# Moving a weight load behind the expert loads, and a token tile into plain column order

## The chip, the cores and the metric

The kernel runs on one core of a Trainium2 chip. The metric is the device time of one execution, in microseconds (us). Three executions of the kernel before took 1326.76, 1328.19 and 1329.02 us; their median is 1328.19 us.

A core has five engines that run their own instruction lists in order and meet at semaphores: TensorE (PE; its weight loads have a row of their own, PEld), VectorE (DVE), ScalarE (ACT), GpSimd (POOL) and SyncE (SP), which here does nothing but start transfers from HBM (the off-chip memory) into on-chip memory.

## The reference, cut to what matters

The program is two transformer blocks over 256 tokens of 1024 features, all in 32-bit floats. The part that the change touches is the second half of the first block: a router picks 8 of 64 experts for each token, and every expert is a small gated network.

```python
h2 = modulate(rms_norm(x, norm2_g[l]), shift2, scale2)      # 256 x 1024
scores = jax.nn.sigmoid((xt @ w_router).astype(jnp.float32))
choice = scores + router_bias
# the best 4 of 8 groups of experts, and in these the best 8 experts
_, eidx = lax.top_k(jnp.where(emask, choice, NEG), TOPK_EXPERTS)
wts = scores at eidx, divided by their sum, times 2.5
...
ye = swiglu(xt[rows], w_gate_e[e], w_up_e[e], w_down_e[e]) * wr[:, None]
...
return routed + swiglu(xt, w_gate_sh, w_up_sh, w_down_sh)   # a shared expert for all tokens
```

`swiglu(x, g, u, d)` is `(silu(x @ g) * (x @ u)) @ d`. Each of the 64 experts has three matrices of 1 MB each; the shared expert's are of the same size.

## The kernel before, in words

The 256 tokens are two blocks of 128, and `b` counts them. `h[:, b, :]` holds the normed and modulated tokens, one token on each partition. For this stage the kernel makes these things out of `h`:

- `tok_t`, the tokens turned (features on partitions), for the router and the shared expert. PE turns them by `transposes(2)` (L2000 for the instruction), whose stationary operand is `h[:, b, c:D:8]`, so every eighth column; ACT copies the result out of the PSUM banks (`tok_turned`, L1152).
- `tok`, the tokens unturned but split in two parts that PE can multiply in its faster 32-bit form: `tok[0]` is the high part, copied by ACT (`tok_high`, L1147, on the memory of `xt_hi`), and `tok[1]` the rest, subtracted by DVE (`tok_rest`, L1745, on the memory of `xt_lo`). Before the change both lie "chunk after chunk": the eight interleaved feature groups of 128 are stored one behind another, so the copy and the subtraction read `h` with a stride of eight elements, and PE reads 128 neighbouring elements as weights.

Then comes the routing. For each block PE multiplies `tok_t` with the router's weights (L2651), ACT takes the sigmoid (`scores`, L1157), and DVE finds the experts in some twenty short, dependent instructions (`route(b)`, L1719 to L1740). When both blocks are routed, PE counts how many tokens each expert has (L2659 to L2666), DVE and PE bring the experts into an order (L1753 to L1778, L2671 to L2674, L2345 to L2348), and `fill(n)` gathers the tokens of the experts: one-hot rows (`pick`) times `tok`, 8 matmuls to a fill (L2231), 56 fills in all. The first four fills stand in a row before the experts begin.

The experts run in 28 turns. One turn multiplies the gathered tokens with the gate and up matrices (L2256), turns the result, multiplies with the down matrix (L2281) and adds it to the sums of the tokens (L2293), with two fills for a later turn between. A turn has two experts, or four small ones. Their matrices come through `ring`, which holds two pairs of experts. SP loads the first two pairs (`load_gate_up`, `load_pair_down`) before the routing is known; they are always experts 63 to 60. The load of every later pair waits on `used_gu`, which PE raises at the end of the gate and up matmuls of the turn whose place in the ring it takes.

The shared expert is spread among this work to keep PE busy. Its first part stands in the middle of the routing. On PE's list the lines are:

```python
            zero_sums().then_inc(M.used_d, 1)
            pe.wait_ge(sh_in, 64)
            sh_chunks(0, 0, range(6))
            pe.wait_ge(rt_sel, 1)
```

`sh_chunks(0, 0, range(6))` is 12 matmuls (L2194) with the gate and up matrices `g_sh`. `sh_in` is raised by 16 by each of four transfers: the two matrices in `g_sh` (L629) and the two halves of the down matrix, `d_sh` (L632). The wait is for all four. `d_sh` itself is first read in turn 3. `rt_sel` is raised by DVE when both blocks are routed.

SP's transfers all stand on one queue. Its list is the order in which it starts them.

Of the kernel before, what the change touches and what calls it, by code (L numbers as in the profile page):

```python
# [28 lines left out]
ALU = mybir.AluOpType  # L29
# [98 lines left out]
def build(nc, a, out):  # L128
    ctx = ExitStack()
    with ctx:  # L130
# [299 lines left out]
        def cols(m):  # L430
# [2 lines left out]

        HALF = {k: (0 if k == 2 else 2 if k == 4 else 4 if k == 9 else 6) for k in (2, 4, 9, 11)}

        tok = [t[:, :, :].rearrange("p c t -> p (c t)").rearrange("p (b c n) -> p b c n", b=TB, c=DC)
               for t in (xt_hi, xt_lo)]

        def score(b):
            return rt[:, (12 + b) * E:(13 + b) * E]  # L440
# [11 lines left out]
        def xg_pair(n):  # L452

            return xg[:, n // 4 % 2, 2 * (n % 4):2 * (n % 4) + 2, :].rearrange("p c r -> p (c r)")

        h_chunks = h[:, :, :].rearrange("p b (n c) -> p b c n", c=DC)

        def pair_bank(c):
            return bank(c // 2)[:, c % 2 * T:(c % 2 + 1) * T]
# [28 lines left out]
        def _(sp):  # L488
# [117 lines left out]
            def load_pair_down(load, pair):  # L606

                if load >= 2:
                    sp.wait_ge(y_ps, 4 * (TURN_OF[load - 2] + 1))
                for j in range(2):  # L610
                    at_ = (4 + j) * UNIT
                    sp.dma_start(ring[:, load % 2, at_:at_ + UNIT], one_row("w_down_e", pair[j], 2))\
                        .then_inc(landed_dn[load % 2], 16)
# [13 lines left out]

            for k, n in enumerate(("w_gate_sh", "w_up_sh")):
                sp.dma_start(g_sh[:, k, :, :], a[n][0].rearrange("(p c) n -> p c n", c=DC)).then_inc(sh_in, 16)  # L629
            sp.wait_ge(in_["mods"], 512)  # L630
            for k in range(2):
                sp.dma_start(d_sh[k], a["w_down_sh"][0][k * P:(k + 1) * P, :]).then_inc(sh_in, 16)  # L632
            sp.wait_ge(M.lo_g, 2 * (G_WO + 1) + 2)
            load_gate_up(0, (E - 1, E - 2))
            load_pair_down(0, (E - 1, E - 2))
            sp.wait_ge(M.used_g, 2 * (G_WO + 1) + 2)
            load_gate_up(1, (E - 3, E - 4))
            load_pair_down(1, (E - 3, E - 4))
            sp.dma_start(final_g, a["final_g"].rearrange("(o n) -> o n", o=1).to_broadcast([P, D])).then_inc(in_["gains"], 16)
            sp.wait_ge(ordered, 1)  # L640
            for _, places, load, _, _ in TURNS[2:]:
# [157 lines left out]
        def _(act):  # L799
# [344 lines left out]
            def tok_high(b):  # L1144

                act.wait_ge(h_ready, 4 + b + 1)
                act.activation(tok[0][:, b, :, :], h_chunks[:, b, :, :], ACT.Copy).then_inc(tok_hi, 1)  # L1147

            def tok_turned(q):

                act.wait_ge(M.xt_ps, 8 + q + 1)
                act.activation(quarter(tok_t, q), quarter_bank(0, q), ACT.Copy).then_inc(M.xt_hi, 1)  # L1152
# [4 lines left out]
                act.activation(score(b), score_bank(b), ACT.Sigmoid).then_inc(rt_sc, 1)  # L1157

            act.wait_ge(M.used_g, 2 * (G_WO + 1) + 2)
            tok_turned(0)  # L1160
            tok_turned(1)
            tok_high(0)
            scores(0)
            tok_turned(2)
            tok_turned(3)
            tok_high(1)
            scores(1)
            sh_silu(0, 0)
            sparse_phase()
# [114 lines left out]
        def _(dve):  # L1284
# [415 lines left out]
            for b in range(TB):  # L1700
                roots(1, b)
                link(scaled(h[:, b, :], x[:, b, :], b, gain2))
                dve.tensor_tensor(h[:, b, :], h[:, b, :], shift2, ALU.add).then_inc(h_ready, 1)
            dve.wait_ge(in_["rbias"], 16)

            def sel01(b):
# [32 lines left out]
                link(dve.reciprocal(tot[:, 1:2], tot[:, 0:1]))  # L1739
                return dve.tensor_scalar(weight(b), sel, tot[:, 1:2], 2.5, ALU.mult, ALU.mult)  # L1740

            def tok_rest(b):

                dve.wait_ge(tok_hi, b + 1)
                dve.tensor_tensor(tok[1][:, b, :, :], h_chunks[:, b, :, :], tok[0][:, b, :, :].bitcast(F32), ALU.subtract)\  # L1745
                    .then_inc(M.xt_lo, 2)

            link(route(0))
            tok_rest(0)
            route(1).then_inc(rt_sel, 1)  # L1750
            tok_rest(1)
            dve.wait_ge(rt_pos, 1)
# [34 lines left out]
            def over():  # L1787
                dve.wait_ge(summed, N_TURN)
                for b in range(TB):
                    ins = dve.tensor_tensor(h_chunks[:, b, :, :], tok[0][:, b, :, :].bitcast(F32),  # L1790
                                            tok[1][:, b, :, :].bitcast(F32), ALU.add)
                ins.then_inc(h_again, 1)
                transposed(0, OV, 4)
                dve.wait_ge(w_back, 1)
                dve.tensor_copy(w_over, bank(4)[:, 0:P].rearrange("p (b e) -> p b e", b=TB)).then_inc(w_there, 1)
                dve.wait_ge(w_there, 1)
                gated_phase("over", weight=w_over)
                dve.wait_ge(OV.used_d, E + 1)
# [191 lines left out]
        def _(pe):  # L1990
# [226 lines left out]
            def sparse_phase():  # L2217
                def fill(n):

                    q = n // 4  # L2220
                    if n > 4:
                        pe.wait_ge(xg_sb, n - 4)
                    if n in (2, 3):
                        pe.wait_ge(xg_first, n - 1)
                    if n % 4 == 0:
                        pe.wait_ge(picked, q + 1)
                    for i in range(2):
                        c = 2 * (n % 4) + i
                        for k in range(2):
                            for b in range(TB):  # L2230
                                last = pe.matmul(fill_bank(n)[:, i * 4 * ROWS:(i + 1) * 4 * ROWS], tok[k][:, b, c, :],  # L2231
                                                 pick[:, q % 2, b, :], start=k == 0 and b == 0 and i == 0,
                                                 stop=k == 1 and b == TB - 1, skip_group_check=True)
                    last.then_inc(ga_ps, 1)
# [554 lines left out]
```

## Time and profile before

| | kernel before |
|---|---|
| median of three runs | 1328.19 us |
| the profiled execution's own time | 1328.19 us |
| its span, first to last instruction | 1326.4 us |
| PE busy | 1219.6 us, 92% of the span |
| DVE busy | 542.3 us, 41% |
| ACT busy | 446.5 us, 34% |
| share of PE on the chain that ended last | 81% |
| share of transfers (DMA) on it | 9% |
| read from HBM | 355.37 MB |

The span leaves out 1.8 us that lie before the first and after the last instruction. The busy time of PE says how much of the time it had something in it, not that it ran at its peak. The chain that ended last goes back from the last instruction to whatever released it, step by step; only what stands on it can change the time. All times in the rows below are counted from the start of the span.

### The profile page before, as it was taken

How to read it: one execution, taken by the hardware profiler on the slowest of the kernel's cores; microseconds unless marked ns; L12 is line 12 of the kernel's file. 1: busy time of each engine (PE TensorE's matmuls, PEld its weight loads, DVE VectorE, ACT ScalarE, POOL GpSimd, SP SyncE). 2: the span in 40 equal slices, each digit the busy share in tenths (PEclk: the TensorE clock that was granted, in tenths of full speed). 3: DMA queues.
4: the chain of work that ended last, by engine and by line, in shares of the span. 5: the costliest groups of instructions: out<-in, count | busy, mean ns of one | idle time of the engine just before them, and what ended most of it. 6: DMA issues, size and time to landing. Idle time of an engine off the chain costs nothing.

```text
span 1326.4 us, 16394 instructions
## 1 busy us (share of the span) xinstructions
PE 1219.6 (92%) x6554; PEld 848.4 (64%) x6554; DVE 542.3 (41%) x810; ACT 446.5 (34%) x657; POOL 44.7 (3%) x66
## 2 busy tenths in 40 slices
PE   5999998799999999789999769999989987999998
PEld 3877777664445444334544247888879765788886
DVE  0555546651112122112221175655467545545544
ACT  1344445231112122112222044433355445443332
POOL 0000000000000000000000020300010001000000
PEclk9899999889999999899999879999989978999999
DMA  9996655668999999999999998465515106465540
GB/s 373 342 357 248 213 202 187 268 252 349 398 420 421 408 421 421 380 422 421 421 422 421 377 271 279 156 215 185 187 60 182 53 1 222 143 199 184 188 141 32
DMA packets 115314, 359.53 MB, mean 271 GB/s; under 512 B 15092, under 2 KB 62629, under 8 KB 84334
## 3 DMA queue, kind: packets, MB, share of 16 engines
q1 hardware_dynamic: 113520, 352.71, 70.3%
q0 software_dynamic: 320, 3.46, 0.7%
q10 hardware_dynamic: 1406, 2.42, 0.5%
q8 instruction: 47, 0.77, 0.2%
q14 instruction: 21, 0.17, 0.0%
HBM read 355.37 MB, written 4.50 MB: 271 GB/s over the span
## 4 chain that ended last, share of the span: by engine, by line
PE 81%; DMA 9%; DVE 5%; ACT 3%; issue 1%; SPq 1%; POOL 1%; DVEq 0%; POOLq 0%; ACTq 0%
PE bank L2013 29%; PE bank L2256 15%; PE bank L2153 9%; DMA ring<-in_w_up_e 7%; PE bank L2281 5%; PE bank L2100 4%; PE bank L2231 3%; PE bank L2293 3%; PE bank L2029 2%; PE bank L2364 1%; PE bank L2386 1%; DMA arena<-in_w_ada 1%; PE bank L2069 1%; PE bank L2142 1%; SPq L603 1%
## 5 line engine op out<-in xcount | busy, mean ns | idle before, releaser
L1299 DVE TENSOR_TENSOR g_lo<-raw_g,g_hi 128x2048 fp32r<-128x2048 f32 (+2 forms) x84 | 192.7, 2295 | 116.6 <-ACT g_hi L822 58.9
L2013 PE MATMUL bank<-g_hi,xt_hi 128*128 128x512 f32 (+1 forms) x576 | 233.8, 406 | 5.8 <-DVE xt_lo L1929 2.2
L2256 PE MATMUL bank<-ring,xg 128*64 128x512 f32 (+1 forms) x1152 | 204.0, 615 | 28.4 <-DMA ring<-in_w_up_e 28.2
L2013 PE MATMUL bank<-g_hi,xt_lo 128*128 128x512 f32 (+1 forms) x576 | 226.8, 394 | 0.0
L2013 PE MATMUL bank<-g_lo,xt_hi 128*128 128x512 f32 (+1 forms) x576 | 226.0, 392 | 0.0
L2256 PEld LDWEIGHTS bank<-ring,xg 128*64 128x64 f32 (+1 forms) x1152 | 64.0, 128 | 163.9 <-issue 160.0
L2013 PEld LDWEIGHTS bank<-g_hi,xt_hi 128*128 128x128 f32 x576 | 110.1, 191 | 35.0 <-issue 10.2
L2013 PEld LDWEIGHTS bank<-g_hi,xt_lo 128*128 128x128 f32 x576 | 109.5, 190 | 23.4
L2013 PEld LDWEIGHTS bank<-g_lo,xt_hi 128*128 128x128 f32 x576 | 110.1, 191 | 20.6
L822 ACT ACTIVATE g_hi<-raw_g 128x2048 fp32r<-128x2048 f32 (+3 forms) x42 | 78.2, 1865 | 79.1 <-PE bank L2013 41.2
L2281 PE MATMUL bank<-ring,a_t 128*64 128x512 f32 (+1 forms) x576 | 102.2, 597 | 1.4 <-DVE pickT L1410 0.9
L1457 DVE SCALAR_TENSOR_TENSOR arena<-arena,w_row_of,bank 128x256 f32<-128x256 f32 x28 | 13.4, 480 | 203.7 <-ACT arena L952 203.7
L820 ACT ACTIVATE g_hi<-raw_g 128x2048 fp32r<-128x2048 f32 x44 | 84.1, 1914 | 22.8 <-PE bank L2013 16.5
L952 ACT ACTIVATE arena<-bank 128x256 f32<-128x256 f32 x28 | 10.8, 385 | 222.5 <-PE bank L2256 222.5
L1442 DVE TENSOR_TENSOR y_lo<-bank,y_hi 128x512 fp32r<-128x512 f32 x56 | 38.7, 692 | 102.9 <-ACT y_hi L938 102.9
L1319 DVE TENSOR_TENSOR d_lo<-raw_d,d_hi 128x2048 fp32r<-128x2048 f32 x20 | 48.5, 2423 | 45.7 <-ACT d_hi L866 45.7
L2281 PEld LDWEIGHTS bank<-ring,a_t 128*64 128x64 f32 (+1 forms) x576 | 30.3, 124 | 52.6 <-issue 48.3
L2153 PE MATMUL bank<-d_hi,at_hi 128*128 128x512 f32 x160 | 62.5, 390 | 0.0
L2153 PE MATMUL bank<-d_hi,at_lo 128*128 128x512 f32 x160 | 62.3, 389 | 0.0
L2153 PE MATMUL bank<-d_lo,at_hi 128*128 128x512 f32 x160 | 62.2, 389 | 0.0
L938 ACT ACTIVATE y_hi<-bank 128x512 fp32r<-128x512 f32 x56 | 33.4, 597 | 70.1 <-PE bank L2281 70.1
L866 ACT ACTIVATE d_hi<-raw_d 128x2048 fp32r<-128x2048 f32 x20 | 38.3, 1917 | 52.5 <-PE bank L2153 52.5
(364 smaller groups left out, 1646.9 us busy)
## 6 DMA issues: line engine op xcount, KB each, us to landing
ring<-in_w_gate_e SPq DMA_DIRECT2D x64, 1024.0 KB, 13.8
ring<-in_w_up_e SPq DMA_DIRECT2D x64, 1024.0 KB, 17.8
ring<-in_w_down_e SPq DMA_DIRECT2D x64, 1024.0 KB, 17.1
raw_g<-in_ffn_w_gu SPq DMA_DIRECT2D x44, 1024.0 KB, 9.4
raw_g<-in_w_in SPq DMA_DIRECT2D x26, 1024.0 KB, 7.3
raw_d<-in_ffn_w_down SPq DMA_DIRECT2D x22, 1024.0 KB, 4.9
ada_d<-in_w_ada SPq DMA_DIRECT2D x16, 1024.0 KB, 7.2
raw_g<-in_w_out SPq DMA_DIRECT2D x8, 1024.0 KB, 5.1
```

The lines of the kernel that those rows point to most:

```text
L820: act.activation(dst, raw_gated(g, u), ACT.Copy).then_inc(S.hi_g, 1)
L822: act.activation(g_hi[:, u, 0:cols], raw_dense(g, u)[:, 0:cols], ACT.Copy).then_inc(S.hi_g, 1)
L1299: dve.tensor_tensor(lo, raw, hi.bitcast(F32), ALU.subtract).then_inc(S.lo_g, 1)
L1319: dve.tensor_tensor(d_lo[:, :], raw_d[:, d % 2, :], d_hi[:, :].bitcast(F32), ALU.subtract)\
L1442: dve.tensor_tensor(lo, bank(5 + m), hi.bitcast(F32), ALU.subtract).then_inc(y_v, 1)
L2013: last = pe.matmul(out_, src[s][:, c, b * P:(b + 1) * P], w((g_hi, g_lo)[m], i), start=start and i == 0 and k == 0, stop=stop and i == len ...
L2100: last = pe.matmul(bank(banks[m // 2])[:, (m % 2) * T:(m % 2 + 1) * T], (g_hi, g_lo)[w][:, u, c * 512 + m * P:c * 512 + (m + 1) * P], (xt_ ...
L2153: last = pe.matmul(bank(2 * b + m), a_hl[i][:, c, b * P:(b + 1) * P], d_hl[w][:, c * D + m * 512:c * D + (m + 1) * 512], start=False, stop ...
L2231: last = pe.matmul(fill_bank(n)[:, i * 4 * ROWS:(i + 1) * 4 * ROWS], tok[k][:, b, c, :], pick[:, q % 2, b, :], start=k == 0 and b == 0 and ...
L2256: last = pe.matmul(bank(4)[r, :].rearrange("p (g n) -> p g n", g=2), xg[:, s // 2 % 2, c, at_:at_ + r.stop - r.start], gate_up_raw(pair, j ...
L2281: last = pe.matmul(bank(5 + m)[r, :], a_t[:, c, r], down_raw(pair, j, c, m), start=c == 0, stop=c == 1, skip_group_check=True)
L2293: last = pe.matmul(bank(2 * b + m), pickT[:, s % 2, b * P:(b + 1) * P], t[:, m * 512:(m + 1) * 512], start=False, stop=s == N_TURN - 1 and ...
```

## The change

Four edits are made together. `tok` loses its chunk order: the copy, the subtraction and the sum in `over` (which runs only when an expert overflows) work on plain rows, and PE takes every eighth column, `tok[k][:, b, c:D:DC]`, as the weights of a fill. On ACT `tok_high(0)` moves to the head of this stage, and `tok_high(1)` from before `scores(1)` to before `scores(0)`. On DVE `tok_rest(0)` moves from between the two `route` calls to before both. On SP the two transfers of `d_sh` move behind the loads of the first two expert pairs.

```diff
-        tok = [t[:, :, :].rearrange("p c t -> p (c t)").rearrange("p (b c n) -> p b c n", b=TB, c=DC)
-               for t in (xt_hi, xt_lo)]
+        tok = [t[:, :, :].rearrange("p c t -> p (c t)").rearrange("p (b n) -> p b n", b=TB) for t in (xt_hi, xt_lo)]
...
-            sp.wait_ge(in_["mods"], 512)
-            for k in range(2):
-                sp.dma_start(d_sh[k], a["w_down_sh"][0][k * P:(k + 1) * P, :]).then_inc(sh_in, 16)
             sp.wait_ge(M.lo_g, 2 * (G_WO + 1) + 2)
             load_gate_up(0, (E - 1, E - 2))
             load_pair_down(0, (E - 1, E - 2))
             sp.wait_ge(M.used_g, 2 * (G_WO + 1) + 2)
             load_gate_up(1, (E - 3, E - 4))
             load_pair_down(1, (E - 3, E - 4))
+            sp.wait_ge(in_["mods"], 512)
+            for k in range(2):
+                sp.dma_start(d_sh[k], a["w_down_sh"][0][k * P:(k + 1) * P, :]).then_inc(sh_in, 16)
             sp.dma_start(final_g, a["final_g"].rearrange("(o n) -> o n", o=1).to_broadcast([P, D])).then_inc(in_["gains"], 16)
...
-                act.activation(tok[0][:, b, :, :], h_chunks[:, b, :, :], ACT.Copy).then_inc(tok_hi, 1)
+                act.activation(tok[0][:, b, :], h[:, b, :], ACT.Copy).then_inc(tok_hi, 1)
...
             act.wait_ge(M.used_g, 2 * (G_WO + 1) + 2)
+            tok_high(0)
             tok_turned(0)
             tok_turned(1)
-            tok_high(0)
+            tok_high(1)
             scores(0)
             tok_turned(2)
             tok_turned(3)
-            tok_high(1)
             scores(1)
...
+            def tok_rest(b):
+
+                dve.wait_ge(tok_hi, b + 1)
+                dve.tensor_tensor(tok[1][:, b, :], h[:, b, :], tok[0][:, b, :].bitcast(F32), ALU.subtract).then_inc(M.xt_lo, 2)
+
+            tok_rest(0)
             dve.wait_ge(in_["rbias"], 16)
...
             link(route(0))
-            tok_rest(0)
             route(1).then_inc(rt_sel, 1)
             tok_rest(1)
...
-                                last = pe.matmul(fill_bank(n)[:, i * 4 * ROWS:(i + 1) * 4 * ROWS], tok[k][:, b, c, :],
+                                last = pe.matmul(fill_bank(n)[:, i * 4 * ROWS:(i + 1) * 4 * ROWS], tok[k][:, b, c:D:DC],
                                                  pick[:, q % 2, b, :], start=k == 0 and b == 0 and i == 0,
                                                  stop=k == 1 and b == TB - 1, skip_group_check=True)
```

SP's list, before, from the shared expert's matrices to the first list entry that waits for the routing (`arena` is the memory in which `g_sh` and the first half of `d_sh` lie):

```order
L629 DMA arena<-in_w_gate_sh 128x2048
L629 DMA arena<-in_w_up_sh 128x2048
L632 DMA arena<-in_w_down_sh 128x1024 [waits in_mods]
L632 DMA d_sh_52<-in_w_down_sh 128x1024
L603 DMA ring<-in_w_gate_e 128x2048 [waits m_lo_g]
L603 DMA ring<-in_w_gate_e 128x2048
L603 DMA ring<-in_w_up_e 128x2048 x2
L612 DMA ring<-in_w_down_e 128x2048 x2
L603 DMA ring<-in_w_gate_e 128x2048 [waits m_used_g]
L603 DMA ring<-in_w_gate_e 128x2048
L603 DMA ring<-in_w_up_e 128x2048 x2
L612 DMA ring<-in_w_down_e 128x2048 x2
```

The same place of the changed kernel, whose line numbers are three lower here:

```order
L626 DMA arena<-in_w_up_sh 128x2048
L600 DMA ring<-in_w_gate_e 128x2048 [waits m_lo_g]
L600 DMA ring<-in_w_gate_e 128x2048
L600 DMA ring<-in_w_up_e 128x2048 x2
L609 DMA ring<-in_w_down_e 128x2048 x2
L600 DMA ring<-in_w_gate_e 128x2048 [waits m_used_g]
L600 DMA ring<-in_w_gate_e 128x2048
L600 DMA ring<-in_w_up_e 128x2048 x2
L609 DMA ring<-in_w_down_e 128x2048 x2
L635 DMA arena<-in_w_down_sh 128x1024 [waits in_mods]
L635 DMA d_sh_52<-in_w_down_sh 128x1024
L636 DMA final_row<-in_final_g 128x1024
```

The two transfers of the down matrix have moved past twelve transfers of 1 MB; only that of the final gains still stands behind them.

PE's list does not change its order. This is where it waits for the four shared transfers, after the change:

```order
L2161 MATMUL bank_3<-zeros 128x512 x2
L2190 MATMUL bank_5<-arena,tok_t 128x256 [waits sh_in]
L2190 MATMUL bank_5<-arena,tok_t 128x256 x5
L2655 MATMUL bank_7<-arena,con 128x64 [waits rt_sel]
L2656 MATMUL bank_7<-arena,con 128x64
L2657 MATMUL bank_7<-arena,ones 128x64
L2662 MATMUL bank_7<-ones,arena 64x1 x4
L2190 MATMUL bank_5<-arena,tok_t 128x256 x2
L2667 MATMUL bank_7<-od,con 64x2 [waits rt_sel]
```

The six rows of L2190 and everything below them stand behind the wait on `sh_in`, the counting of the routed tokens (L2655 to L2662) among them. (A matmul in this list is two in the trace where its operands are plain 32-bit floats.)

## Rows read from the trace of the kernel before

**Rows 1.** The chain that ended last, 225 to 300 us: start, length, what.
```profile
273.79 2.02 DVE xt_lo L1745
275.81 0.14 DVE arena L1719
...
283.20 4.05 PE bank L2231 x32
...
288.09 7.02 PE bank L2256 x32
```
**Rows 2.** SP's queue, 230 to 262 us: start, time to issue, engine, line, transfer.
```profile
235.25 0.61 SPq L632 DMA_DIRECT2D d_sh<-in_w_down_sh  x1
250.88 0.80 SPq L603 DMA_DIRECT2D ring<-in_w_gate_e  x2
259.23 0.94 SPq L612 DMA_DIRECT2D ring<-in_w_down_e  x2
260.21 2.01 SPq L639 DMA_DIRECT2D final_row<-in_final_g  x1
```
**Rows 3.** Lines L632, L612 (256 to 270 us) and L639 alone: issue to landing.
```profile
DMA to landing us min/median/max: 9.9/10.4/10.8
...
DMA to landing us min/median/max: 22.5/23.5/24.5
...
DMA to landing us min/median/max: 25.3/25.3/25.3
```
**Rows 4.** PE in order of time, 273 to 284 us; brackets: idle before, releaser.
```profile
274.26 1.91 PE L2165 MATMUL bank<-zeros 128*128 128x512 bf16 x4
275.97 3.33 PE L2194 MATMUL bank<-arena,tok_t 128*128 128x256 f32 x12
279.85 0.43 PE L2659 MATMUL bank<-arena,con 128*128 128x64 f32 x2 [0.55 <-DVE arena L1740]
```
**Rows 5.** L2194 alone by windows: window, length, PE busy, PEld busy, PEclk, DMA share, GB/s.
```profile
275.90:277.15 1.25, 1.18 (x3) 1.00 (x3) 0.51 1.01 419
277.15:279.30 2.15, 2.15 (x10) 1.53 (x9) 1.00 1.03 427
```
**Rows 6.** Windows: length, busy of PE, PEld, DVE, ACT, POOL, PEclk, DMA share, GB/s.
```profile
260.00:263.70 3.70, 0.00 (x0) 0.00 (x0) 2.69 (x3) 1.18 (x3) 2.97 (x4) 0.51 1.02 430
263.70:275.90 12.20, 12.15 (x52) 10.81 (x53) 8.22 (x29) 7.96 (x9) 0.33 (x1) 0.50 1.01 422
...
551.90:557.00 5.10, 5.10 (x25) 1.33 (x29) 0.00 (x0) 0.00 (x0) 0.00 (x0) 0.50 1.02 424
557.10:560.00 2.90, 2.90 (x32) 0.85 (x28) 0.00 (x0) 0.00 (x0) 0.00 (x0) 1.00 0.93 387
...
283.60:295.30 11.70, 11.70 (x72) 6.50 (x70) 3.19 (x17) 3.63 (x19) 0.00 (x0) 1.00 0.02 6
```
**Rows 7.** The chain, 290 to 345 us, where it passes through SP's queue.
```profile
312.47 12.28 DMA ring<-in_w_up_e
...
324.89 7.17 PE bank L2256 x64
```
**Rows 8.** PE's waits by releaser, 300 to 770 us: total, times, longest.
```profile
PE bank L2256 <- DMA ring<-in_w_up_e: 28.2, 7, 8.8
```
**Rows 9.** DVE and ACT in order of time, 262 to 300 us.
```profile
269.62 0.23 DVE L1719 TENSOR_TENSOR arena<-arena 128x64 f32<-128x64 f32 x1 [3.02 <-ACT arena L1157]
...
274.51 0.23 ACT L1157 ACTIVATE arena<-bank 128x64 f32<-128x64 f32 x1 [0.93 <-PE bank L2651]
```
**Rows 10.** Strided and plain reads, by line: ns min/median/max, then first and last start.
```profile
L832 ACT ACTIVATE h_tok<-x_res x2: 1056/1056/1057, 258.9 to 260.2; 128x1024 f32<-128x1024 f32 x2
...
L1669 DVE TENSOR_TENSOR h_tok<-h_tok,att x2: 1225/1226/1226, 229.3 to 231.7; 128x1024 f32<-128x1024 f32 x2
...
230.60 1.16 PE L2000 MATMUL bank<-con,h_tok 128*128 128x128 f32 x8 [2.58 <-DVE h_tok L1669]
...
203.83 1.03 PE L2624 MATMUL bank<-con,att 128*128 128x128 f32 x8
```

More of the change, by code:

```diff
@@ L454, in xg_pair @@
             return xg[:, n // 4 % 2, 2 * (n % 4):2 * (n % 4) + 2, :].rearrange("p c r -> p (c r)")
-        h_chunks = h[:, :, :].rearrange("p b (n c) -> p b c n", c=DC)
         def pair_bank(c):
@@ L1740, in route @@
                 return dve.tensor_scalar(weight(b), sel, tot[:, 1:2], 2.5, ALU.mult, ALU.mult)
[L1742 to L1746, printed above, removed]
             link(route(0))
-            tok_rest(0)
             route(1).then_inc(rt_sel, 1)
@@ L1789, in over @@
                 for b in range(TB):
-                    ins = dve.tensor_tensor(h_chunks[:, b, :, :], tok[0][:, b, :, :].bitcast(F32),
-                                            tok[1][:, b, :, :].bitcast(F32), ALU.add)
+                    ins = dve.tensor_tensor(h[:, b, :], tok[0][:, b, :].bitcast(F32), tok[1][:, b, :].bitcast(F32), ALU.add)
                 ins.then_inc(h_again, 1)
```

## The prediction

> **What bounds the kernel now.** I read the chain that ended last first: 81% of it is PE, so the question is which releases stand between PE's pieces where the change works, 250 to 300 us. Its rows there [rows 1] go through DVE: it has routed block 0, subtracts the strided rest of the tokens (2.02 us at 273.79), routes block 1 from 275.81, and PE goes on with the counting at 279.85 [rows 4]. Then PE fills (283.20) and begins turn 0 at 288.09. So one strided subtraction lies openly on the chain, and the change takes it off.
>
> Next I read PE's own order of time at that place [rows 4]. Before the counting PE ran L2165 and then the first 12 matmuls of the shared expert, begun at 275.97, and it stood idle for only 0.55 us before 279.85. These 12 are behind the wait on `sh_in`, that is, behind the transfers of `d_sh`. So I read SP's queue: in the kernel before `d_sh` was issued at 235.25 and landed 10.8 us later, at 246.1, thirty microseconds before PE asked for it [rows 2, 3]. The wait is there, but it never showed.
>
> Last, the transfers. The twelve expert loads are issued from 250.88 on, and the queue moves 419 to 430 GB/s without a gap all the way [rows 5, 6]. The last down load, whose issue begins half way through a row of 0.94 us, at 259.70, lands after 24.5 us, at 284.2; `final_g`, issued at 260.21, lands after 25.3 us, at 285.5 [rows 2, 3]. What is issued later lands later, however small: `final_g` is 0.5 MB and took its full turn behind the rest. From 283.6 to 295.3 the queue is empty (6 GB/s) [rows 6].
>
> **What the moved transfers cost.** `d_sh` is two transfers of 0.5 MB. They now stand exactly where `final_g` stood. The first therefore lands where that did, at 285.5. The second comes one such piece later; `final_g` itself came 1.3 us after its 1 MB predecessor, so 285.5 + 1.3 = 286.8. Nothing is won for the expert loads by the move: the first pair waits for DVE's progress (`lo_g`) until 250.88 and the second for PE's (`used_g`), and `d_sh` had landed before either.
>
> PE is through with L2165 at about 276.2 as before and then waits until 286.8, some 10.6 us. Queued behind the waiting matmul are the shared matmuls, the counting, both ordering steps, the fills and turn 0; DVE waits for the counting, ACT for the fills, SP for `ordered` and `used_gu`. All restart from here:
>
> - From the landing to the first matmul: 0.1 us.
> - The 12 shared matmuls. At the low clock (0.51, that is 1.2 GHz) three of them fill 275.97 to 277.2, 0.43 us each; at full clock nine fill 277.2 to 279.1, 0.216 each [rows 5]. Which clock will PE have? From 260.0 to 263.7, with nothing on PE, it was 0.51 [rows 6]; this was the end of an idle time shorter than 10.6 us, so I take the low clock at the restart. With dense matmuls from 551.9 on, after another idle time, the clock stayed at 0.50 until 557.0, 5.1 us, and was full in the next window [rows 6]. I take this: 12 x 0.427 = 5.1 us, all at the low clock.
> - From the counting to turn 0, all at full clock: 288.09 − 279.85 = 8.2 us [rows 1, 4]. DVE comes to it earlier (its strided subtraction of block 1 is done), but PE's two last shared matmuls, 1 us, cover what it needs, so I count no gain.
>
> Turn 0 then begins at 286.8 + 0.1 + 5.1 + 8.2 = 300.2 instead of 288.1: 12.1 us late.
>
> Does the rest give any of it back? The loads of later pairs cannot start before `used_gu` of turns 0 and 1; the queue lies empty until then. In the rows the load that turn 1 releases is on the chain from 312.47 for 12.28 us, and PE starts turn 2 at 324.89, when it has landed [rows 7]. So both PE and the transfers hang on turn 0's start, there is no slack between, and PE's 28.2 us of waits for loads later on [rows 8] move with the loads. All 12.1 us reach the end.
>
> **What the other edits bring.** The copies on ACT become plain: an ACT instruction over the same 128x1024 took 1.06 us with plain rows [rows 10]. Whether they take that or twice as much, and stand before the turned tokens or behind, decides only when the scores are ready. The subtraction of block 0 should take 1.23 us instead of 2.02, as the plain two-input form does [rows 10], and moves into the 3.02 us in which DVE waited for the scores before 269.62 [rows 9]. Without the wait on `sh_in` this would be the gain: block 1's scores are ready at 274.7 [rows 9], so its routing could start at 274.8 instead of 275.8, one microsecond earlier; but PE would have its 12 shared matmuls until 279.3 [rows 4], so the counting moves from 279.85 to 279.3 at best: 0.5 us. With the wait, the routing ends at 278.9 and PE comes to it at 292.0. That gain is hidden, and so would a loss on ACT or DVE be, up to 13 us. I count 0.
>
> The fills read their weights with a stride of eight. The near rows are the transposes, which do so already: 8 strided ones took 1.16 us at full clock, 8 plain ones 1.03 [rows 10]. Less the last one's own length, 0.27 us, that is 127 against 109 ns each; but the strided row began after an idle time, and its first matmul alone took 0.1 us longer. I take 113 against 109. Taken over, 4 ns x 448 matmuls (56 fills of 8) is 1.8 us (8 us at 18 ns), and of this only the 32 matmuls ahead of turn 0 (0.1 us) stand free of the turns that the loads pace. I take 0.1. From below it could be nothing. From above the weight load could double; it is about half of the 109 ns of a transposition, so 54 ns x 448 = 24 us, if nothing covered it.
>
> DVE's rows show something of the kind: 2.02 us strided [rows 1] against 1.23 plain [rows 10]. The Trainium skill's page "SBUF — State Buffer", section "Door 1: The DMA port swizzle", says that memory is read in lines of 16 bytes and that each access that goes to a new line pays; with a stride of eight floats every weight is on a new line. By that rule the fills would carry up to the 24 us (a rival below); by the transposes' row some 2 us. DVE's rows agree with the rule, the transposes' do not, and they are the nearer ones.
>
> **Sum.** 12.1 + 0.1 + 0 = 12.2 us on the profiled execution's 1328.19 us (span 1326.4 and 1.8 around it), which is also the median: 1340.4 us.
>
> **The rivals.**
>
> 1. *The small transfers do not queue, and the edits on ACT and DVE do what they look made for.* If `d_sh` landed before PE asks (about 276), the wait would stay hidden and only the 0.5 us would be left: 1327.7 us, not slower than before. It decides at a landing near 276.7: until 276.2 PE is busy anyway, and the next 0.5 us use up the gain; every later microsecond is a loss. For it: 0.5 MB is 1.3 us of transfer. Against: `final_g`, as small, took 25.3 us at the same place. Chance 4%.
> 2. *The delay is taken back in the turns.* The expert stage has 28.2 us of PE waits for loads; if the loads were not held by turn 0, these could swallow 12 us: 1328 us. Against: the queue is empty from 283.6 to 295.3 and waits for PE, then PE waits for it [rows 6, 7]. Chance 3%.
> 3. *The clock.* If PE resumed at full clock, the 12 matmuls would take 2.6 us: 1338.0. If it stayed low as long as after 263.7, where PE was busy for over 12 us at 0.50 with small matmuls [rows 6], the 8.2 us after the shared matmuls would also run slow, up to 6 us more: 1346.5. These are the edges of the forecast's own range, not other stories. Together 15%.
> 4. *The strided weights double the weight loads.* 16 fill matmuls a turn x 54 ns is 0.9 us a turn; a part is covered where PE waits for loads. On top of the delay, between 1342 and 1364; I give 1352. Chance 5%.
>
> **How the numbers follow.** The forecast, delay with a low clock of about 5 us, has 73%: 1340.4 us. With the clock's edges it makes up 88%. The range 1337 to 1345 holds the forecast and most of its edges, some 83%. This kernel can tell a change from none at about 0.2%, 2.7 us. Faster than that needs something that no case has: 1%. Within it are rivals 1 and 2: 7%. Slower: 92%.
>
> **What would show it.** In the profile of the changed kernel: an idle time of 10 to 11 us of PE before the first L2190, ended by the transfer of `w_down_sh`; that transfer landing at 286 to 287 us, some 26 us after its issue; the routing on DVE of block 1 starting near 274.8; PEclk 0.5 under the 12 matmuls; turn 0 at about 300; a queue that is empty from about 286 to 307; fills with an unchanged pace, 32 matmuls in 4.05 us as in [rows 1]. The prediction is wrong if PE does not wait there, if turn 2's distance to turn 0 has become shorter by microseconds, or if the fills got slower by tens of ns each.

## The result and the profile after

The changed kernel takes 1376.57 us (median of 4 runs, 1374.15 to 1377.81); its ratio to the kernel before is 1.0364 (95% interval 1.0346 to 1.0381). The kernel before takes 1328.13 us by the median of its four runs of the same set, so this is 48 us more, where 12 were forecast. The profiled execution has a span of 1373.8 us, 47.4 more than before.

The page of the changed kernel's profile, its lines on the engines, on the shares of the chain and on the fills (a line on the fills gives the count, then busy us and mean ns, then the idle time before):

```profile
span 1373.8 us, 16392 instructions
PE 1271.6 (93%) x6551; PEld 900.1 (66%) x6554; DVE 540.8 (39%) x810; ACT 444.5 (32%) x657; POOL 43.6 (3%) x66
PE 85%; DMA 6%; DVE 4%; ACT 3%; issue 1%; SPq 1%; POOL 1%; DVEq 0%; POOLq 0%; ACTq 0%
L2227 PE MATMUL bank<-pick,xt_hi 128*128 128x256 f32 x224 | 77.1, 426 | 0.2 <-DVE over_i L1451 0.2
L2227 PEld LDWEIGHTS bank<-pick,xt_hi 128*128 128x128 f32 x224 | 63.5, 332 | 20.0 <-issue 19.7
L2227 PE MATMUL bank<-pick,xt_lo 128*128 128x256 f32 x224 | 72.4, 405 | 0.0
L2227 PEld LDWEIGHTS bank<-pick,xt_lo 128*128 128x128 f32 x224 | 64.9, 338 | 0.0
```

PE is busy for 52 us longer and its weight loads for another 52 us. L2227 is the line of the fills (L2231 before); it has come up among the costliest groups, where it was not before. The share of transfers on the chain fell from 9% to 6%, although one more of them stands on it now: in the turns PE waits less for its loads, as it reaches them later.

The chain of the changed kernel, 260 to 310 us (start, length, what), answers to [rows 1]:

```profile
262.52 23.93 DMA d_sh<-in_w_down_sh
286.45 0.04 issue
286.50 4.84 PE bank L2190 x12
291.33 0.17 PE bank L2655 x2
...
294.24 7.70 PE bank L2227 x32
...
302.77 7.02 PE bank L2252 x32
```

Two things stand here that [rows 1] do not have. The transfer of `d_sh` is on the chain, lands at 286.45 and releases the twelve shared matmuls (L2190 here), as forecast (286.8). And the 32 fill matmuls take 7.70 us instead of 4.05, which was not. Turn 0 begins at 302.77, so 14.7 us late: 11.0 by the wait and what follows it, and 3.65 by the fills.

PE's own order of time (start, length, and in brackets the idle time before and what ended it) answers to [rows 4]:

```profile
286.50 4.84 PE L2190 MATMUL bank<-arena,tok_t 128*128 128x256 f32 x12 [10.56 <-DMA d_sh<-in_w_down_sh]
```

The windows (length, busy of PE, PEld, DVE, ACT, POOL, PEclk, DMA share, GB/s) answer to [rows 6]:

```profile
276.00:286.40 10.40, 0.00 (x0) 0.00 (x0) 3.45 (x14) 0.00 (x0) 0.00 (x0) 0.50 0.96 393
286.50:290.50 4.00, 4.00 (x10) 3.19 (x11) 0.00 (x0) 0.00 (x0) 0.00 (x0) 0.50 0.01 5
290.60:294.00 3.40, 3.40 (x31) 2.83 (x29) 1.39 (x8) 0.28 (x1) 0.00 (x0) 1.00 0.00 0
```

There are 10.56 us of idle time, ended by the transfer; the granted clock stands at 0.50 (1.2 GHz) through it and for 4 us of work, then at full. DVE, in contrast, did what the edit was made for, by its own order of time:

```profile
266.33 1.22 DVE L1705 TENSOR_TENSOR xt_lo<-h_tok,xt_hi 128x1024 fp32r<-128x1024 f32 x1
269.37 0.23 DVE L1723 TENSOR_TENSOR arena<-arena 128x64 f32<-128x64 f32 x1 [1.82 <-ACT arena L1154]
274.59 0.22 DVE L1723 TENSOR_TENSOR arena<-arena 128x64 f32<-128x64 f32 x1 [1.14 <-ACT arena L1154]
278.40 0.25 DVE L1744 TENSOR_SCALAR arena<-arena 128x64 f32<-128x64 f32 x1
```

The subtraction of block 0 is plain, 1.22 us, and hidden; both routings begin when their scores are there, and the second ends at 278.65 (278.40 + 0.25). PE reaches the counting 12.7 us later, at 291.33.

PE's waits in the expert turns, 300 to 820 us, beside [rows 8]:

```profile
PE bank L2252 <- DMA ring<-in_w_up_e: 11.8, 3, 5.3
```

**The account.** The fills' pace can be read off the first 32: before, (4.05 − 0.28) / 31 = 0.122 us apart, after, (7.70 − 0.40) / 31 = 0.235; single starts in the trace, one fill matmul to the next, lie 0.119 and 0.240 apart. So the 448 matmuls need 0.121 us more each, 54 us in all; PE's busy time grew by 52. The fills are as slow where nothing disturbs them: in the first 32 the clock is full and the queue empty (PEclk 1.00, 2 GB/s from 294.24 to 301.90). Of the 54 us, 28.2 − 11.8 = 16.4 took the place of waits for expert loads (the kernel before has no further such wait up to 820 us). 54.2 − 16.4 = 37.8 us, and with the late first fill (294.0 instead of 283.2, 10.8 us) 48.6 us. The traces show the same split: the first fill starts 10.8 us later, from there to the last gate and up matmul it takes 513.2 us instead of 475.8, so 37.4 more, and what follows is 0.8 us shorter. In all that is the 47.4 of the spans.

### The profile page after: what moved, and what is told of

The parts are those of the page before. It is cut to its first block, busy times and chain, and to the rows that moved or that the text cites. A ratio compares the mean times of both kernels' runs of the same rounds, so it can differ in the third digit from the quotient of the medians.

```text
span 1373.8 us, 16392 instructions
## 1 busy us (share of the span) xinstructions
PE 1271.6 (93%) x6551; PEld 900.1 (66%) x6554; DVE 540.8 (39%) x810; ACT 444.5 (32%) x657; POOL 43.6 (3%) x66
## 4 chain that ended last, share of the span: by engine, by line
PE 85%; DMA 6%; DVE 4%; ACT 3%; issue 1%; SPq 1%; POOL 1%; DVEq 0%; POOLq 0%; ACTq 0%
PE bank L2009 28%; PE bank L2252 15%; PE bank L2149 9%; PE bank L2227 7%; PE bank L2277 6%; PE bank L2096 4%; PE bank L2289 3%; DMA ring<-in_w_up_e 2%; DMA d_sh<-in_w_down_sh 2%; PE bank L2025 1%; PE bank L2360 1%; PE bank L2190 1%; PE bank L2382 1%; DMA arena<-in_w_ada 1%; PE bank L2065 1%
## 5 line engine op out<-in xcount | busy, mean ns | idle before, releaser
L2252 PE MATMUL bank<-ring,xg 128*64 128x512 f32 (+1 forms) x1152 | 202.2, 605 | 13.5 <-DMA ring<-in_w_up_e 11.8
L2227 PE MATMUL bank<-pick,xt_hi 128*128 128x256 f32 x224 | 77.1, 426 | 0.2 <-DVE over_i L1451 0.2
L2227 PEld LDWEIGHTS bank<-pick,xt_hi 128*128 128x128 f32 x224 | 63.5, 332 | 20.0 <-issue 19.7
L2227 PE MATMUL bank<-pick,xt_lo 128*128 128x256 f32 x224 | 72.4, 405 | 0.0
L2227 PEld LDWEIGHTS bank<-pick,xt_lo 128*128 128x128 f32 x224 | 64.9, 338 | 0.0
L929 ACT ACTIVATE xg<-bank 128x512 f32<-128x512 f32 x56 | 33.5, 597 | 91.4 <-PE bank L2227 91.4
```

Of the source, the lines that this page charges most:

```text
L2252: last = pe.matmul(bank(4)[r, :].rearrange("p (g n) -> p g n", g=2), xg[:, s // 2 % 2, c, at_:at_ + r.stop - r.start], gate_up_raw(pair, j ...
```

## The experiments

Two theories stood against each other. A: the delay costs 11 us and the strided weights of the fills the rest. B: the strided weights cost little, as forecast, and the late start throws the loads of the expert turns out of step. One part of the change alone tells them apart.

### The transfers alone

```diff
-            sp.wait_ge(in_["mods"], 512)
-            for k in range(2):
-                sp.dma_start(d_sh[k], ...).then_inc(sh_in, 16)
...
             load_pair_down(1, (E - 3, E - 4))
+            sp.wait_ge(in_["mods"], 512)
+            for k in range(2):
+                sp.dma_start(d_sh[k], ...).then_inc(sh_in, 16)
```

> The kernel before with one edit: the two transfers of d_sh stand behind the twelve first expert loads on SP's list. Theory A (the changed kernel lost about 11 us at the wait on sh_in and about 36 us net in the fills, whose strided weights take 0.24 us a matmul instead of 0.12): turn 0 begins 11 us late, fills stay at 4.05 us for the first 32, total 1328.1 + 11 = 1339 us (1338 to 1341). Theory B (the fills' slowness is small change; what cost 48 us is the late start, which throws the loads of the expert turns out of step): 1360 us or more.

Measured: 1338.55 us against 1327.69 of the kernel before, run beside it, ratio 1.0071 (1.0042 to 1.0100): 0.7% slower, a small difference but clear of the interval. Its chain, same stretch:

```profile
263.12 23.93 DMA d_sh<-in_w_down_sh
287.09 4.83 PE bank L2194 x12
292.88 1.06 PE bank L2194 x4
294.83 3.81 PE bank L2231 x32
299.48 7.02 PE bank L2256 x32
```

The same wait, fills as quick as before, turn 0 at 299.48: 11.4 us late. Over all, 10.9 us by the medians. That is theory A, and it is also the mechanism of the forecast, to within 1.3 us. Nothing of the delay is taken back in the turns: from the first fill to the last gate and up matmul this trace has 475.3 us, the kernel before 475.8. B falls.

### The layout alone

```diff
-        tok = [t[:, :, :].rearrange("p c t -> p (c t)").rearrange("p (b c n) -> p b c n", b=TB, c=DC)
+        tok = [t[:, :, :].rearrange("p c t -> p (c t)").rearrange("p (b n) -> p b n", b=TB) ...
...
-                act.activation(tok[0][:, b, :, :], h_chunks[:, b, :, :], ACT.Copy).then_inc(tok_hi, 1)
+                act.activation(tok[0][:, b, :], h[:, b, :], ACT.Copy).then_inc(tok_hi, 1)
...
-                                last = pe.matmul(..., tok[k][:, b, c, :],
+                                last = pe.matmul(..., tok[k][:, b, c:D:DC],
```

> The kernel before with one edit: tok in plain rows, so that ACT and DVE read and write plain rows and the fills take every eighth column as weights; order on all engines and d_sh as before. Theory A: 448 fill matmuls x 0.12 us = 54 us more PE work, of which some 16 us vanish in PE's waits for expert loads: about 1328.1 + 38 = 1366 us (1360 to 1372); the first 32 fill matmuls take 7.7 us. Theory B: 1330 us or less, since no start is late.

Measured: 1361.72 us, ratio 1.0250 (1.0209 to 1.0290), 34 us slower. Its chain:

```profile
274.76 3.06 PE bank L2191 x12
280.81 7.73 PE bank L2228 x32
289.39 7.02 PE bank L2253 x32
```

The first fills come 2.4 us earlier than in [rows 1], at 280.81. Of these, 1.4 lie ahead of the whole stage, whose first transposition starts at 262.33 here and at 263.75 before; about 1 us goes to the plain reads on ACT and DVE. The first 32 fill matmuls lose 3.7. The rest is lost in the turns: 512.0 us from the first fill to the last gate and up matmul, 36.2 more than before and within 1.2 of the changed kernel. 10.9 of the one part and 34.0 of the other make 44.9 of the 48; the 34.0 is known to about 5 us by its interval, so the sum does not show a further cause.

### The changed kernel with the transfers put back

The edit is the first diff, the other way round, on the changed kernel.

> The changed kernel with the two transfers of d_sh put back ahead of the expert loads. Theory A: the wait on sh_in is hidden again, the strided fills stay: 1376.6 - 11 = 1365.5 us (1362 to 1368), about as much as the layout alone. Theory B: the loads are in step again, 1330 us.

Measured: 1362.4 us, ratio 1.0251 (1.0210 to 1.0292). As slow as the layout alone, so the order on ACT and DVE adds nothing that can be measured, and putting the transfers back wins 14 us (11 expected). Its chain at the fills:

```profile
281.99 7.69 PE bank L2227 x32
290.53 7.02 PE bank L2252 x32
```

Turn 0 begins 12.2 us earlier than in the changed kernel (290.53 against 302.77); in the kernel before the same wait cost 11.4 there. The fills begin 1.2 us earlier than in [rows 1]: without the wait the plain reads and the new order on ACT and DVE show by that much.

### DVE's subtraction alone

```diff
+            tok_rest(0)
             dve.wait_ge(in_["rbias"], 16)
...
             link(route(0))
-            tok_rest(0)
             route(1).then_inc(rt_sel, 1)
```

> The kernel before with one edit: DVE's tok_rest(0), still strided, moves from between the two routings to before both. Theory A (the step of the prediction on this edit): it fits into DVE's 3.0 us wait for the scores, block 1's routing starts 0.9 us earlier, PE is busy with the shared matmuls until 279.3, so 0.5 us is won: 1327.6 us. Rival: the copy on ACT that it waits for (strided, done at 268.3) makes it end after the scores are there (269.6), then it holds routing 0 up by 0.7 us and the net is 0 to -0.3 us.

Measured: 1328.45 us, ratio 1.0009 (0.9982 to 1.0036): no difference. The trace shows the gain where it was expected, and how small it is. Its chain no longer goes through DVE between 263.88 and 287.32; these are its last pieces:

```profile
274.61 1.71 PE bank L2165 x4
276.31 3.12 PE bank L2194 x12
279.44 0.17 PE bank L2659 x2
...
282.44 4.04 PE bank L2231 x32
...
287.32 7.02 PE bank L2256 x32
```

Turn 0 begins 0.8 us earlier than in [rows 1], with PE's first transposition of the stage 0.1 us later. A gain of this size is below what the runs can tell.

### At which stride the cost sets in

The diffs from here on are shortened; `flat[k]` is the memory of `tok[k]` as plain rows. The chunk layout stays, and ACT and DVE work as before, so the fills gather mixed-up features.

```diff
-                                last = pe.matmul(..., tok[k][:, b, c, :],
+                                last = pe.matmul(..., tok_w(k, b, c),
...
+        def tok_w(k, b, c):
+            s = (2, 4)[k]
+            g, r = c // s, c % s
+            return flat[k][:, b, g * s * P + r:(g + 1) * s * P:s]
```

> The kernel before, chunk layout kept, but the fills read their weights of the high part with a stride of 2 elements and those of the rest with a stride of 4 (as many elements, other ones, so that features are mixed up in the gathered tokens). Theory A1 (the cost sets in when neighbours no longer share a 16-byte line): stride 2 costs little, at most a quarter of the 0.12 us, stride 4 the whole 0.12 us a matmul. Theory A2 (any stride costs the same): both 0.24 us a matmul, and 1362 us as with stride 8. With A1 about 1340 us.

One run: 1339.47 us, against a median of 1327.18 of the kernel before. Its loads by line and tile (ns min/median/max), the high part at stride 2 and the rest at stride 4:

```profile
L2238 PEld LDWEIGHTS bank<-pick,xt_hi x224: 192/198/338, 281.2 to 736.8; 128*128 128x128 f32 x112
L2238 PEld LDWEIGHTS bank<-pick,xt_lo x224: 307/329/337, 281.5 to 737.2; 128*128 128x128 f32 x112
```

Two pieces of its time line on PE:

```profile
333.98 0.40 PE L2238 MATMUL bank<-pick,xt_hi 128*128 128x256 f32 x2
334.22 0.63 PE L2238 MATMUL bank<-pick,xt_lo 128*128 128x256 f32 x2
```

In the kernel before, at stride 1, the same loads had:

```profile
L2231 PEld LDWEIGHTS bank<-pick,xt_hi x224: 186/189/201, 283.2 to 723.3; 128*128 128x128 f32 x112
```

Two matmuls at stride 2 take 0.40 us, as at stride 1; at stride 4, 0.63. Stride 2 costs a load 9 ns and the pace nothing; stride 4 costs 140 ns and nearly the whole of what stride 8 costs. The layout in memory and the work of ACT and DVE are those of the kernel before, so it is the stride of the weights alone that slows a fill. The Trainium skill's page "SBUF — State Buffer", section "Door 1: The DMA port swizzle", says that memory is read in lines of 16 bytes and that full bandwidth needs at least two hits in a line; a stride of 2 takes two floats out of each line and a stride of 4 one. On the fills the trace agrees with it: 9 ns more at stride 2, 140 at stride 4.

### The number format

```diff
-                                                 pick[:, q % 2, b, :], start=...
+                                                 pick[:, q % 2, b, :].bitcast(F32), start=...
...
+            return v.bitcast(F32)      # weights: stride 8 for the high part, 1 for the rest
```

> The kernel before, chunk layout kept, with the fills' operands read as plain 32-bit floats (two matmuls in the trace for each), the high part's weights with a stride of 8, the rest's with a stride of 1. Theory A (the fast 32-bit form reads its weights in two passes, the plain form's matmul and the transposition in one): strided loads about 194 ns against 140 ns as in the transposes, and a pace set by the stream of 256 columns (0.216 us as in L2194), the same for both parts. Rival (strided loads always take about 337 ns): high part's matmuls at 0.24 us or more, the rest's at 0.216. Total 1375 to 1390 us by the doubled number of matmuls.

One run: 1454.78 us, far above the range of both. The range was worked out too low for either theory: 896 matmuls at 0.216 us or more are at least 194 us in place of the 54 of the kernel before, and the waits for loads could cover only 28 of the difference. The total does not tell the two apart; the loads do:

```profile
L2238 PEld LDWEIGHTS bank<-pick,xt_hi x448: 312/336/338, 283.6 to 854.1; 128*128 128x128 f32 x150
L2238 PEld LDWEIGHTS bank<-pick,xt_lo x448: 190/190/209, 284.5 to 855.0; 128*128 128x128 f32 x150
```

336 ns at stride 8 and 190 at stride 1 in the plain form too, and the starts lie 0.239 us apart in the high part and 0.216 in the rest. So the rival holds. The idea that the fast 32-bit form reads its weights twice, and a transposition once because it is in the plain form, falls. In a matmul a load with this stride is slow in either form.

### Whether the load adds to the stream or runs beside it

```diff
-                        last = pe.matmul(out_, src[s][:, c, b * P:(b + 1) * P], w((g_hi, g_lo)[m], i),
+                        first = (c // 4) * 4 * T + b * 2 * T + c % 4
+                        x_w = src[s] as one row of 2048: [:, first:first + 509:4]
+                        last = pe.matmul(out_, x_w, w((g_hi, g_lo)[m], i),
```

(In the gate and up matmuls of the two feed-forward blocks, all but the first group of each.)

> The kernel before, but in the two feed-forward blocks of the second half the gate and up matmuls (L2013, 512 columns streamed, 960 of them) read their weights with a stride of 4 (other elements of the same tiles, so that these products are wrong). Theory H (a strided weight load runs beside the stream of the matmul ahead of it, and the pace is the longer of the two): 0.225 us becomes 0.24 us, 960 x 0.015 = 14 us more, about 1342 us. Rival S (it adds its 0.12 us whatever is streamed): 960 x 0.12 = 115 us more, about 1443 us, less what other waits there cover.

One run: 1341.92 us (1342 expected by theory H). Its loads and matmuls by line and tile (L2017):

```profile
L2017 PEld LDWEIGHTS bank<-g_hi,xt_hi x152: 308/309/311, 806.1 to 967.1; 128*128 128x128 f32 x152
L2017 PE MATMUL bank<-g_hi,xt_hi x152: 394/400/592, 806.2 to 967.4; 128*128 128x512 f32 x152
```

Its window over the gate and up groups of the first block:

```profile
806.00:971.00 165.00, 165.00 (x726) 155.46 (x725) 81.63 (x58) 64.22 (x58) 11.25 (x2) 1.00 0.56 189
```

The same stretch of the kernel before:

```profile
803.00:964.00 161.00, 161.00 (x731) 133.85 (x730) 82.32 (x59) 64.23 (x58) 11.24 (x2) 1.00 0.58 195
```

The loads are slow here too (309 ns), but the matmuls that stream 512 columns grow by little: from the first to the last transposition of its gated product the block takes 165.4 us instead of 160.7, the second block the same, 9.5 us for 960 matmuls or 10 ns each. The other 5 us of the 14.7 between this run and the median before lie outside these stretches; the runs of the kernel before spread over more than that. Matmul starts lie 0.237 us apart instead of 0.227, and 0.233 with 256 columns at the same stride: twice the stream, nearly the same pace. So theory H: load and stream run side by side and the longer one sets the pace. A fill streams only 256 columns, at a pace of 0.119 us with plain weights; loads at stride 8 can follow each other only every 0.24. The same 0.24 stood even at the low clock, in the changed kernel at 314.4 to 316 us, where PEclk was 0.50:

```profile
314.98 0.68 PE L2227 MATMUL bank<-pick,xt_hi 128*128 128x256 f32 x2
315.46 0.68 PE L2227 MATMUL bank<-pick,xt_lo 128*128 128x256 f32 x2
```

Two fill matmuls in 0.48 us (315.46 − 314.98), at half the clock: the strided read does not follow PE's clock. A plain load does. In the kernel before, at a granted clock of 0.50 from 234.5 to 236.1 us, one took 0.33 us where it takes 0.19 at full clock:

```profile
234.56 0.33 PEld L2013 LDWEIGHTS bank<-g_hi,xt_hi 128*128 128x128 f32 x1
```

### What the stride did in the row that the forecast used

```diff
-                    ins = pe.transpose(bank(base + q)[...], h[:, b, 4 * (q % 2) + i:D:DC], ident)
+                    ins = pe.transpose(bank(base + q)[...], h[:, b, (4 * (q % 2) + i) * P:(4 * (q % 2) + i + 1) * P], ident)
...
-                        last = pe.transpose(bank(6)[:, o:o + P], a_sb[:, b, c:FF:2], ident)
+                        last = pe.transpose(bank(6)[:, o:o + P], a_sb[:, b, c * P:(c + 1) * P], ident)
```

> The kernel before, but the transposes of h (L2000) and of the gated product in the feed-forward blocks (L2142) read 128 neighbouring columns instead of every eighth or every second (other features in each chunk, so the products behind them are wrong); the transposes of the turns (L2266) stay at every second. Question: did the stride cost anything in the row on which the prediction relied? Theory C (a stride lengthens the weight load of a transposition too, 194 ns against 140, but the pace of 112 ns hides it): L2000's load falls to 140 ns at full clock and its pace to 108. Theory D (the 54 ns come from something else, as stride 2 shows them too while stride 2 costs a fill nothing): loads stay at 190 ns or more with plain columns. Total within 2 us of before.

One run: 1328.64 us (1331.56 for the kernel before, one run beside it). Its first transposes with plain columns, by its time line:

```profile
229.87 1.09 PE L2000 MATMUL bank<-con,h_tok 128*128 128x128 f32 x8 [2.58 <-DVE h_tok L1669]
```

The loads of the transposes at L2142 with plain columns, by line and tile:

```profile
L2142 PEld LDWEIGHTS bank<-con,arena x88: 138/139/142, 803.8 to 1312.3; 128*128 128x128 f32 x88
```

and in the kernel before, with every second column:

```profile
L2142 PEld LDWEIGHTS bank<-con,arena x88: 196/204/212, 802.9 to 1311.8; 128*128 128x128 f32 x88
```

Eight strided transposes took 1.16 us [rows 10], eight plain ones take 1.09. The load of a strided transposition falls from 194 to 140 ns with plain columns (from 204 to 139 at L2142, at stride 2). Theory C: the stride did slow those loads, by 54 to 65 ns, and their pace, 113 ns against 109, hid it.

### The transfers between the two pairs

```diff
             load_pair_down(0, (E - 1, E - 2))
+            sp.wait_ge(in_["mods"], 512)
+            for k in range(2):
+                sp.dma_start(d_sh[k], ...).then_inc(sh_in, 16)
             sp.wait_ge(M.used_g, 2 * (G_WO + 1) + 2)
```

> The kernel before with the two transfers of d_sh between the loads of the first and of the second expert pair. Theory A (one queue, landings in the order of issue): d_sh lands 2.6 us after the last down load of the first pair, at 272, ahead of the 276 at which PE asks, so no idle time before the shared matmuls; the second pair lands 2.5 us later, long before turn 1. Total 1328 us, no change. Rival (anything behind expert loads comes late): idle time of microseconds before the shared matmuls, 1331 us or more.

One run: 1329.02 us (1331.56 for the kernel before, one run beside it). The second transfer was issued at 255.0 and landed 16.5 us later, at 271.5 (272 expected):

```profile
275.54 4.06 PE L2194 MATMUL bank<-arena,tok_t 128*128 128x256 f32 x12
```

No idle time stands before the shared matmuls. What decides is the place in the queue against the moment at which PE asks, as the forecast had it, and not the neighbourhood of large loads.

### A kernel that should beat both

```diff
+            tok_rest(0)
             dve.wait_ge(in_["rbias"], 16)
...
-            sh_chunks(0, 0, range(6))
+            sh_chunks(0, 0, range(4))
...
-            sh_chunks(0, 0, range(6, DC)).then_inc(sh_pe, 1)
+            sh_chunks(0, 0, range(4, DC)).then_inc(sh_pe, 1)
```

> The kernel before with tok_rest(0) ahead of both routings and four chunks of the shared expert (8 matmuls) instead of six ahead of the counting. Theory: the routing ends at 278.9, PE's 8 matmuls end at 278.4, so the counting starts at 279.0 instead of 279.85; the four matmuls moved behind the counting add 0.4 us there beyond what DVE needs. Net 0.4 us faster: 1327.8 us, which the measurement cannot tell from 1328.2. Rival: the low clock lasts longer, since PE idles more before the counting; then 1 to 2 us slower.

Measured: 1327.88 us, ratio 1.0007 (0.9980 to 1.0035). It beats the changed kernel by 49 us and cannot be told from the one before. In its trace the counting begins at 278.83 (279.0 expected) and turn 0 at 287.52, 0.6 us earlier than before: that is what these edits can reach in the order of the routing.

## Why the prediction was wrong, step by step

**The moved transfers: right in mechanism and size.** Landing forecast 286.8, found 286.45. It came 23.9 us after its issue, where some 26 were forecast, since SP needed 2.1 us for each of the two and issued the second only at 262.52; the landing did not move by that. Idle time 10 to 11 us forecast, found 10.56. The twelve matmuls at the low clock, 5.1 us forecast, found 4.84, with the clock up again after 4 us. Alone, this part was forecast at 12.1 us and measured at 10.9. The counting to turn 0, 8.2 us forecast, took 11.4, of which 3.65 are the fills; without these it was 0.4 us shorter than forecast: DVE's subtraction of block 1 no longer falls into it.

**Nothing given back: right.** With the transfers alone moved, the turns took 475.3 us instead of 475.8, so a late turn 0 moved everything behind it.

**The ACT and DVE edits: right.** Hidden behind the wait in the changed kernel; DVE's alone won 0.8 us on the trace, and nothing in the time.

**The fills: wrong, and this is the whole error.** The step was "The near rows are the transposes ... I take 113 against 109. Taken over, 4 ns x 448", of which the sum took 0.1 us. It measured 121 ns a matmul, 54 us, and 38 of them reached the end. Two faults are in it. I read the pace of the transposes and not their weight loads: these were 194 ns strided and 140 plain in that same trace, and the pace hides whatever runs beside the stream. But the loads' 54 ns would have given 24 us, less than half of the 54. And I took over a number from a transposition to a matmul, whose load pays more for the same stride: 148 ns (189 to 337). The upper end of this term, a doubling of the load from 54 to 108 ns with 24 us in all, was too low for the same reason: the 54 ns were half of a transposition's pace. They are by chance the number that the loads of the transposes show. None of the rows ahead of the prediction has a matmul whose weights are read with a stride, and why a transposition's load pays so much less for the same stride is not shown by any run here.

**The rival that had it: at 5%, and priced at 1352 us.** "The strided weights double the weight loads" was the mechanism. Its chance was too small: DVE's strided rows spoke for it, and one row against it. The line rule of the Trainium skill's page "SBUF — State Buffer", section "Door 1: The DMA port swizzle", spoke for it too. Its price was too small because the term was. With 0.121 us a matmul it would have given 1340.4 + 54 − 16 = 1378.

**The cover: partly right.** I wrote that the turns are paced by the loads and counted only the 32 first matmuls, as if all slower work in the turns were free. The waits of 28.2 us [rows 8] are all the cover there is, and 16.4 of them were used. A stage in which both PE and the queue are nearly full covers only its waits, not each turn's work.

## What to carry to other kernels

- A strided read that is taken away from one engine may come back on another. Here it went from four instructions of ACT and DVE, which lost 3.7 us by it in all (one of the four stood on the chain), to 448 weight loads of PE with 0.12 us each. Count the readers of a tile before its layout is changed.
- A pace is the longer of load and stream; it says nothing of the other one. When a load's cost is the question, look at the weight loads' own rows too, and take them from the same kind of instruction with the same number of columns. A load's row is not its cost either: plain loads of 189 ns stood beside matmuls 119 ns apart.
- A transfer costs what is ahead of it in its queue. Before one is moved, look for whoever waits for its semaphore, and not only for its data: `sh_in` stood in front of matmuls that need no part of `d_sh`.

## What the runs showed of the hardware

- A matmul's weight load of 128 columns of 32-bit floats takes 189 ns at stride 1, 198 at stride 2, 329 at stride 4 and 337 at stride 8, and paces matmuls of 256 columns at 0.119, 0.12, 0.233 and 0.240 us (before, stride 2 and 4, after). At stride 8 it is the same in the fast and in the plain 32-bit form (337 and 336 ns), and the pace stays 0.24 us at half the clock, where a plain load grows from 187 to 332 ns.
- Beside a stream of 512 columns a load at stride 4 costs 10 ns a matmul.
- A transposition's load behaves otherwise: 140 ns plain, 194 at stride 8, and 204 at stride 2 already. Why stride 2 costs it 65 ns and a matmul 9, and stride 8 costs it 54 and a matmul 148, stays open; no run here takes the two apart.
- ACT's copy of 128x1024 takes 2.09 us reading with a stride of eight and 1.06 plain; DVE's subtraction 2.02 and 1.22. They gain a factor of 1.6 to 2 from plain rows, about what PE's loads lose.
